# Attention output transposed by DMA, head by head, and gated in place, in a fused decoder layer on eight cores

## The chip, the cores and the metric

The kernel runs on the 8 cores of one Trainium2 chip. Every core runs the same program on its own 4 of the 32 sequences, and the cores exchange nothing. The metric is the device time of the slowest core, in microseconds (us).

A core has five engines, which run their own instruction streams and wait for one another by semaphores: TensorE (PE, matmuls; its weight loads are the rows PEld), VectorE (DVE), ScalarE (ACT), GpSimd (POOL) and SyncE (SP, which here only issues DMAs). An engine executes its stream in order, so an instruction that waits holds up all behind it.

## The reference

One decoder layer over x (32, 2048, 1024). One input projection feeds latent attention (A), a pooling mixer (B) and two gates:

```python
h = x @ w_in
x_q, x_kv, k_rope_raw, gate_a, u_pool, gate_b = jnp.split(h, splits, axis=-1)
# 512, 256, 64, 512, 512, 512 columns
q  = (rms_norm(x_q, q_norm_g) @ w_uq)      # 4 heads, 128 + 64 rotary
kv = (rms_norm(x_kv, kv_norm_g) @ w_ukv)   # 4 heads, keys 128 and values 128
o  = softmax(causal(q k^T * 192**-0.5)) @ v            # per head
y_a = o * silu(gate_a)
y_b = (trailing window mean of u - u) @ pool_w * pool_scale * silu(gate_b)
mix = concat([y_a, y_b]) @ w_out
out = layer_norm(2**0.25 * x + mix) * ln_g + ln_b
```

## The kernel before

**Tiling.** A core works through 16 groups n of 512 tokens, 4 per sequence (tg = n mod 4). Matmuls are in bf16 and accumulate in the 8 PSUM banks. x^T comes from the host in transposed form and is loaded by GpSimd's queue one group ahead; keys (`Kn`, `kdup`) and values (`Vaug`, with a column of ones that gives the softmax's denominator) stay in SBUF for the sequence.

**A group.** The input projection has 19 chunks of 128 columns (`chunk`, L312 to L319, matmuls at L317), each 8 matmuls of 128 x 512: 0 to 3 make the queries' latent, 4 and 5 that of keys and values, 6 the rotary key, then 4 of the pooled branch, 4 of gate A (`sga`, at place 11 in the order), 4 of gate B (`sgb`, at place 15). Chunks 0 to 5 of group n+1 are "early": they are computed at the end of group n. The others run in the list `MIDDLE`, mixed with the second projections. Then come the scores: step s is one block of 128 keys for one head and all 512 queries (L443, L445), with 4(tg+1) blocks a head, and the weighted values of step s-3 behind it (`weighted_values`, L404). ScalarE makes the exponentials (L562), GpSimd masks the 4 diagonal blocks of each head (L292).

**The hand-off between groups (L448 to L483).** VectorE normalises each head's output in two halves (two token tiles each) into `on` (token on the partition; L753, L755, semaphore `v_on`). The early chunks of n+1 stand beside the last score steps: chunk 0 at step 4nkb-2, chunk 4 at the last weighted values, chunk 5 after them. Then TensorE transposes `on` tile by tile (16 transposes, L462, into four PSUM banks), VectorE multiplies each tile with gate A on the way to `yT` (L774, `v_yTa`), TensorE sums the squares of the queries' latent over partitions (`ssq_q`, L375, two matmuls with ones, `p_ssq`), and runs the output projection (L480): 8 halves k, each 8 matmuls that contract over 4 head rows of `yT` and 4 rows of branch B, token tile k//2, columns half k%2. `ssq_kv` (L380, L382) stands behind k = 1. The squares are added in pairs by GpSimd first (`add_squares`, L266 to L271, semaphore `g_sq`, 3 a group). VectorE adds the residual (L793), ScalarE takes the moments (`moments`, L504), and VectorE normalises in two passes (`normalise`, L675 and L680, `v_fin`): tile 0 within the group, tiles 1 to 3 in the next group, mixed with the rotary key and the keys.

**Queues.** SyncE issues per group four residual loads, the positions of the next group and four stores (L239 to L250), each behind a semaphore. At the start GpSimd's queue issues, in this order: half of x^T, w_in chunk 0, the other half, chunks 1 to 3 in one load, the two constant matrices, chunks 4 to 6 (`XKV:U`), gate A's, gate B's, then x^T of group 1 and w_out (L255 to L282), and only then the first `add_squares`. SyncE loads w_ut (L232) once chunks 1 to 3 are there.

**The fold.** The pool weights are folded into w_in's columns of the pooled branch once, at the start (`fold_pool`, L298, matmuls at L308): it waits for pool_w, pool_scale and w_ut (`d_fold` at 48) and VectorE's scaling of them (L595). On TensorE it stands behind chunks 0 to 5, `ssq_q(0)`, `ssq_kv(0)` and chunk 6 of group 0, and ahead of all else.

```python
for tt in range(4):
    pe.wait_ge(v_on, 8 * n + 7 + tt // 2)
    if tt == 3 and n + 1 < NG:
        pe.wait_ge(a_chunk, NA * (n + 1) + 5)
    pv = banks[O_BANK[tt]][:].bitcast(BF16)[:, 0:512].rearrange("p (a b) -> p a b", a=4)
    for h in range(4):
        t = pe.transpose(out=pv[:, h, :], in_=on[:, tt, h * 128:(h + 1) * 128], identity=ident)
    t.then_inc(p_oT, 1)
```

## Time and profile before

| | |
|---|---|
| median of 3 runs | 1348.13 us (1347.55 to 1371.57) |
| the profiled execution | 1347.37 us |
| its span on the slowest core | 1346.3 us (all cores 1343.1 to 1346.3) |
| mean granted TensorE clock | 0.993 to 0.997 of full speed |
| busy: TensorE | 1285.4 us (95%) |
| busy: ScalarE, VectorE, GpSimd | 59%, 57%, 12% |
| DMA | 102.19 MB, mean 76 GB/s |

The profile shows one execution on the slowest core. Times are from the span's start. Matmuls are pipelined: the duration of one (379 ns for 128 x 512) is longer than the distance between two. Each row of a timeline gives start, duration, engine, line, operation, output and inputs, how many instructions were merged into it, and in brackets how long the engine had been idle and what ended that.

### The profile page before, as it was taken

What the parts mean: (1) busy time and instruction counts of PE and PEld (TensorE: products, weight loads), DVE (VectorE), ACT (ScalarE), POOL (GpSimd) and SP (SyncE); (2) the same over time, 40 slices, a digit from 0 to 9 for tenths busy, and PEclk for the clock granted to TensorE, in tenths of its full rate; (3) what the DMA queues carried; (4) which work ended last, traced back from release to release, by engine and by line L of the source; (5) the groups of instructions that cost most, each with busy time, mean ns of one, the idle gap of its engine ahead of it and who ended that gap; (6) DMA issues with size and microseconds to landing.
All of it is one profiled execution on the core that took longest, in us unless ns stands there. A gap on an engine that the chain in (4) does not pass through costs nothing.

```text
span 1346.3 us, 26029 instructions; the slowest of 8 cores (1343.1 to 1346.3 us)
## 1 busy us (share of the span) xinstructions
PE 1285.4 (95%) x7836; PEld 673.1 (50%) x7984; DVE 772.6 (57%) x1430; ACT 790.5 (59%) x1633; POOL 155.5 (12%) x350
## 2 busy tenths in 40 slices
PE   3899999999999999999999999999999999999995
PEld 1544545546544454544644455464554445455463
DVE  0558656383385848446267675728428674754825
ACT  1345665658645465765854556575665456566483
POOL 2010110200202030010111102020020201101000
PEclk9999999999999999999999999999999999999998
DMA  9952223040131404123023222303204141220301
GB/s 163 218 131 83 84 63 103 10 140 17 33 134 33 133 1 124 42 50 116 2 63 102 64 102 48 119 2 94 72 3 132 35 129 35 79 86 2 125 2 63
DMA packets 27925, 102.19 MB, mean 76 GB/s; under 512 B 3472, under 2 KB 3600, under 8 KB 27024
## 3 DMA queue, kind: packets, MB, share of 16 engines
q1 hardware_dynamic: 22176, 77.64, 16.9%
q0 software_dynamic: 5616, 22.87, 9.9%
q8 instruction: 71, 1.16, 0.4%
q14 instruction: 62, 0.51, 0.1%
HBM read 89.82 MB, written 33.55 MB: 92 GB/s over the span
## 4 chain that ended last, share of the span: by engine, by line
PE 88%; DVE 4%; DMA 3%; issue 3%; ACT 2%; POOL 1%; DVEq 0%; another core or an unknown queue 0%; ACTq 0%; POOLq 0%; SPq 0%
PE pb L317 36%; PE pb L480 16%; PE pb L404 9%; PE pb L445 8%; PE pb L443 7%; PE pb L347 5%; PE pb L337 2%; PE pb L341 2%; DMA w_in_bf<-w_in 1%; DMA Vaug<-w_ut 1%; ACT pT L562 1%; PE pb L462 1%; DVE qr L708 1%; DVE pws L653 1%; PE pb L308 1%
## 5 line engine op out<-in xcount | busy, mean ns | idle before, releaser
L317 PE MATMUL pb<-xT,w_in_bf 128*128 128x512 bf16 x2386 | 552.4, 381 | 25.1 <-DMA xT<-x_tr 16.0
L317 PEld LDWEIGHTS pb<-xT,w_in_bf 128*128 128x128 bf16 x2432 | 235.2, 98 | 296.8 <-issue 28.6
L562 ACT ACTIVATE pT<-pb 128x512 bf16<-128x512 f32 (+3 forms) x640 | 319.3, 534 | 50.8 <-PE pb L445 33.6
L404 PE MATMUL pb<-Vaug,pT 128*128 128x129 bf16 x2176 | 228.3, 220 | 6.5 <-POOL pT L292 5.8
L404 PEld LDWEIGHTS pb<-Vaug,pT 128*128 128x128 bf16 x2176 | 168.9, 98 | 123.9 <-issue 13.5
L480 PE MATMUL pb<-w_out_bf,yT 128*128 128x512 bf16 x1003 | 224.7, 379 | 2.3 <-DVE yT L774 1.2
L445 PE MATMUL pb<-qr,kdup 128*128 128x512 bf16 (+3 forms) x640 | 221.5, 347 | 2.8
L753 DVE RECIPROCAL rs<-pb 128x2 f32<-128x2 f32 x128 | 21.8, 171 | 328.6 <-PE pb L404 325.4
L443 PE MATMUL pb<-qn,Kn 128*128 128x512 bf16 (+3 forms) x588 | 202.4, 344 | 4.9 <-DVE qn L698 4.9
L292 POOL TENSOR_SCALAR_AFFINE_SELECT pT<-pT 128x128 bf16<-128x128 bf16 x256 | 75.9, 308 | 1024.2 <-ACT pT L562 1019.5
L480 PEld LDWEIGHTS pb<-w_out_bf,yT 128*128 128x128 bf16 x1024 | 97.8, 98 | 120.8 <-issue 7.1
L542 ACT ACTIVATE sgb<-pb 128x512 bf16<-128x512 f32 x64 | 38.2, 597 | 126.7 <-PE pb L317 114.4
L793 DVE SCALAR_TENSOR_TENSOR xres<-xres,pb 128x512 f32<-128x512 f32 x128 | 85.3, 684 | 47.4 <-PE pb L480 47.4
L347 PE MATMUL pb<-xq_bf,w_uq_bf 128*128 128x512 bf16 x377 | 90.3, 379 | 0.6
L546 ACT ACTIVATE sga<-pb 128x512 bf16<-128x512 f32 x64 | 38.2, 597 | 89.4 <-PE pb L317 89.4
L680 DVE SCALAR_TENSOR_TENSOR xres<-xres,mv,lnb_bc 128x1024 f32<-128x1024 f32 x64 | 82.2, 1284 | 9.2 <-DVE xres L675 9.2
L675 DVE SCALAR_TENSOR_TENSOR xres<-xres,mv,lng_bc 128x1024 f32<-128x1024 f32 x64 | 82.0, 1281 | 0.5
L510 ACT ACTIVATE spare<-xres,mv 128x1024 bf16<-128x1024 f32 x64 | 73.5, 1148 | 5.9
L490 ACT ACTIVATE xq_bf<-pb 128x512 bf16<-128x512 f32 x64 | 38.2, 597 | 65.4 <-PE pb L317 64.6
L443 PEld LDWEIGHTS pb<-qn,Kn 128*128 128x128 bf16 x640 | 62.7, 98 | 19.0 <-issue 5.9
L445 PEld LDWEIGHTS pb<-qr,kdup 128*128 128x128 bf16 x640 | 62.6, 98 | 8.6
L551 ACT ACTIVATE ubuf<-pb 128x512 f32<-128x512 f32 x64 | 36.3, 590 | 47.0 <-PE pb L317 47.0
(88 smaller groups left out, 1095.7 us busy)
## 6 DMA issues: line engine op xcount, KB each, us to landing
xres<-x SPq DMA_DIRECT2D x64, 512.0 KB, 7.7
out<-xres SPq DMA_DIRECT2D x64, 512.0 KB, 2.7
xT<-x_tr POOLq DMA_DIRECT2D x32, 512.0 KB, 8.1
scrX<-positions SPq DMA_DIRECT2D x16, 256.0 KB, 8.3
w_in_bf<-w_in POOLq DMA_DIRECT2D x2, 1024.0 KB, 42.6
w_out_bf<-w_out POOLq DMA_DIRECT2D x1, 2048.0 KB, 74.4
Vaug<-w_ut SPq DMA_DIRECT2D x1, 2048.0 KB, 17.8
w_in_bf<-w_in POOLq DMA_DIRECT2D x2, 768.0 KB, 23.1
```

The source lines that it names most:

```text
L292: gp.affine_select(out=block, in_=block, pattern=[[1, 128]], compare_op=ALU.is_ge, fill=0.0, base=0, channel_multiplier=-1).then_inc(g_mas ...
L317: m = pe.matmul(banks[bank][:], lhsT=w_in_bf[:, ORDER[i], kc, :], rhs=xT[:, n % 2, kc, :], start=(kc == 0), stop=(kc == 7))
L347: m = pe.matmul(banks[bank][:], lhsT=w_uq_bf[:, kc, b - 8, :], rhs=xq_bf[:, kc, :], start=(kc == 0), stop=(kc == 3))
L404: m = pe.matmul(banks[pb][:, g0:g0 + 129], lhsT=pT[:, step % 4, ql * 128:(ql + 1) * 128], rhs=Vaug[:, kb, h, :], start=(kb == 0 and ql % 2 ...
L443: pe.matmul(banks[bank][:, c0:TG], lhsT=Kn[:, h, kb * 128:(kb + 1) * 128], rhs=qn[:, h, c0:TG], start=True, stop=False)
L445: m = pe.matmul(banks[bank][:, c0:TG], lhsT=kdup[:, kb * 128:(kb + 1) * 128], rhs=qr[:, h, c0:TG], start=False, stop=True)
L480: m = pe.matmul(banks[RING[k]][:], lhsT=yT[:, c, tt * 128:(tt + 1) * 128], rhs=w_out_bf[:, c, half * 512:(half + 1) * 512], start=(c == 0) ...
L510: act.activation(out=spare[:], in_=xres[:, tt, :], func=AF.Square, bias=mv[:, tt, 0:1], scale=1.0, accum_out=mv[:, tt, 1:2]).then_inc(a_ln, 1)
L562: act.activation(out=pT[:, step % 4, c0:TG], in_=banks[s % 4][:, c0:TG], func=AF.Exp, scale=SCALE).then_inc(a_exp, 1)
L675: ve.scalar_tensor_tensor(out=xt, in0=xt, scalar=mv[:, tt, 0:1], in1=lng_bc[:], op0=ALU.add, op1=ALU.mult).then_inc(v_fin, 1)
L680: ve.scalar_tensor_tensor(out=xt, in0=xt, scalar=mv[:, tt, 1:2], in1=lnb_bc[:], op0=ALU.mult, op1=ALU.add).then_inc(v_fin, 1)
L793: ve.scalar_tensor_tensor(out=xh, in0=xh, scalar=ALPHA, in1=banks[RING[k]][:], op0=ALU.mult, op1=ALU.add, accum_out=sums[:, tt, half:half ...
```

## The change

- `on` is transposed by 16 DMAs a group, issued by SyncE as soon as half a head is normalised, from `on` into rows 0 to 3 of `yT`; each head has its own semaphore `d_oT[h]`. VectorE gates each head in `yT` itself (`gate`), head h-1 behind the normalising of head h. TensorE's transposes, their banks and `p_oT` go.
- The early chunks start one score step later, so that chunks 3, 4 and 5 stand behind the last weighted values. The output projection waits once for all four heads.
- The squares of the queries are added down to one tile by a third addition on GpSimd, and `ssq_q` is one matmul.
- w_in's first chunks come in separate loads; the loads of the gates' weights wait, on GpSimd's queue, for `d_fold`, in front of x^T of group 1, w_out and `add_squares(0)`.
- Tile 1's first normalising pass moves in front of the last residuals of its group; in the last group both passes do, and the last tile is normalised and stored in two halves.

```diff
-        d_win = [sem(f"d_win{i}") for i in range(5)]
+        d_win = [sem(f"d_win{i}") for i in range(8)]
...
-            sp.wait_ge(d_win[1], 16)
+            sp.wait_ge(d_win[3], 16)
             sp.dma_start(out=stg_ut, in_=w_ut).then_inc(d_fold, 16)
...
+                for h in range(4):
+                    for tt in range(4):
+                        if tt % 2 == 0:
+                            sp.wait_ge(v_on, 8 * n + 2 * h + tt // 2 + 1)
+                        sp.dma_start_transpose(out=yT[:, h, tt * 128:(tt + 1) * 128],
+                                               in_=on[:, tt, h * 128:(h + 1) * 128]).then_inc(d_oT[h], 16)
                 for tt in range(4):
                     sp.wait_ge(v_fin, 8 * n + 2 * tt + 2)
-                    sp.dma_start(out=out_t[n, tt], in_=xres[:, tt, :]).then_inc(d_store[tt], 16)
+                    if n == NG - 1 and tt == 3:
+                        sp.dma_start(out=out_t[n, tt][:, 0:512], in_=xres[:, tt, 0:512]).then_inc(d_store[tt], 16)
+                        sp.wait_ge(v_fin, 8 * NG + 2)
+                        sp.dma_start(out=out_t[n, tt][:, 512:1024], in_=xres[:, tt, 512:1024]).then_inc(d_store[tt], 16)
+                    else:
+                        sp.dma_start(out=out_t[n, tt], in_=xres[:, tt, :]).then_inc(d_store[tt], 16)
...
             gp.dma_start(out=xT[:, 0, 4:8, :], in_=x_tr[0, :, 4:8, :]).then_inc(d_x[0], 16)
-            gp.dma_start(out=w_in_bf[:, XQ + 1:XKV], in_=w_in[:, XQ + 1:XKV]).then_inc(d_win[1], 16)
+            for c in range(1, 4):
+                gp.dma_start(out=w_in_bf[:, XQ + c], in_=w_in[:, XQ + c]).then_inc(d_win[c], 16)
             gp.dma_start(out=mats_bf[:], in_=cst_mats).then_inc(d_mats, 16)
-            gp.dma_start(out=w_in_bf[:, XKV:U], in_=w_in[:, XKV:U]).then_inc(d_win[2], 16)
-            gp.dma_start(out=w_in_bf[:, GA:GB], in_=w_in[:, GA:GB]).then_inc(d_win[3], 16)
-            gp.dma_start(out=w_in_bf[:, GB:NCH], in_=w_in[:, GB:NCH]).then_inc(d_win[4], 16)
+            gp.dma_start(out=w_in_bf[:, XKV:KR], in_=w_in[:, XKV:KR]).then_inc(d_win[4], 16)
+            gp.dma_start(out=w_in_bf[:, KR], in_=w_in[:, KR]).then_inc(d_win[5], 16)
             gp.memset(smalls[:], 0.0).then_inc(g_small, 1)
             gp.memset(ubuf[:, :, 0:HALO], 0.0).then_inc(g_small, 1)
+
+            gp.wait_ge(d_fold, 48)
+            gp.dma_start(out=w_in_bf[:, GA:GB], in_=w_in[:, GA:GB]).then_inc(d_win[6], 16)
+            gp.dma_start(out=w_in_bf[:, GB:NCH], in_=w_in[:, GB:NCH]).then_inc(d_win[7], 16)
...
+                gp.wait_ge(g_sq, 4 * n + 2)
+                gp.tensor_tensor(out=sq_bf[:, 0, :], in0=sq_bf[:, 0, :], in1=sq_bf[:, 2, :], op=ALU.add).then_inc(g_sq, 1)
                 gp.wait_ge(a_chunk, NA * n + 6)
                 gp.tensor_tensor(out=sqkv[:, 0, :], in0=sqkv[:, 0, :], in1=sqkv[:, 1, :], op=ALU.add).then_inc(g_sq, 1)
...
-                for c in range(2):
-                    pe.wait_ge(g_sq, 3 * n + c + 1)
-                    m = pe.matmul(banks[Q_BANK][:], lhsT=ones, rhs=sq_bf[:, 2 * c, :], start=(c == 0), stop=(c == 1))
-                m.then_inc(p_ssq, 1)
+                pe.wait_ge(g_sq, 4 * n + 3)
+                pe.matmul(banks[Q_BANK][:], lhsT=ones, rhs=sq_bf[:, 0, :], start=True, stop=True).then_inc(p_ssq, 1)
...
-                    if n + 1 < NG and s >= 4 * nkb - 2:
-                        early_chunk(n + 1, s - 4 * nkb + 2)
+                    if n + 1 < NG and s >= 4 * nkb - 1:
+                        early_chunk(n + 1, s - 4 * nkb + 1)
                 if n + 1 < NG:
+                    early_chunk(n + 1, 4)
                     early_chunk(n + 1, 5)
-
-                for tt in range(4):
-                    pe.wait_ge(v_on, 8 * n + 7 + tt // 2)
-                    if tt == 3 and n + 1 < NG:
-                        pe.wait_ge(a_chunk, NA * (n + 1) + 5)
-                    pv = banks[O_BANK[tt]][:].bitcast(BF16)[:, 0:512].rearrange("p (a b) -> p a b", a=4)
-                    for h in range(4):
-                        t = pe.transpose(out=pv[:, h, :], in_=on[:, tt, h * 128:(h + 1) * 128], identity=ident)
-                    t.then_inc(p_oT, 1)
                 if n + 1 < NG:
                     ssq_q(n + 1)
...
-                    pe.wait_ge(v_yTa, 4 * n + (2, 3, 3, 4, 4, 4, 4, 4)[k])
+                    if k == 0:
+                        pe.wait_ge(v_yTa, 4 * n + 4)
                     if n + 1 < NG:
-                        if k == 4:
-                            pe.wait_ge(a_chunk, NA * (n + 1) + 6)
+                        if k in (3, 4):
+                            pe.wait_ge(a_chunk, NA * (n + 1) + k + 2)
...
+            def gate(n, h):
+                ve.wait_ge(d_oT[h], 64 * (n + 1))
+                ve.tensor_tensor(out=yT[:, h, :], in0=yT[:, h, :], in1=sga[:, h, :], op=ALU.mult).then_inc(v_yTa, 1)
+
...
                 if n > 0:
-                    finish(n - 1, 1)
+                    normalise(n - 1, 1, 1)
                 roped_key(n)
...
+                    if h > 0:
+                        gate(n, h - 1)
...
-                for tt in range(4):
-                    pv = banks[O_BANK[tt]][:].bitcast(BF16)[:, 0:512].rearrange("p (a b) -> p a b", a=4)
-                    ve.wait_ge(p_oT, 4 * n + tt + 1)
-                    ve.tensor_tensor(out=yT[:, 0:4, tt * 128:(tt + 1) * 128], in0=pv, in1=sga[:, :, tt * 128:(tt + 1) * 128],
-                                     op=ALU.mult).then_inc(v_yTa, 1)
+                gate(n, 3)
...
                     if tt == 2:
                         normalise(n, 0, 1)
-            for tt in range(1, 4):
-                finish(NG - 1, tt)
+                        normalise(n, 1, 0)
+                        if n == NG - 1:
+                            normalise(n, 1, 1)
+            finish(NG - 1, 2)
```

## Rows read from the trace of the kernel before

**Rows 1.** The page's engines: busy us, share of the span, instructions.

```profile
PE 1285.4 (95%) x7836; PEld 673.1 (50%) x7984; DVE 772.6 (57%) x1430; ACT 790.5 (59%) x1633; POOL 155.5 (12%) x350
```

**Rows 2.** The page's chain that ended last, by engine.

```profile
PE 88%; DVE 4%; DMA 3%; issue 3%; ACT 2%; POOL 1%; DVEq 0%; another core or an unknown queue 0%; ACTq 0%; POOLq 0%; SPq 0%
```

**Rows 3.** The timeline at the end of group 3: the hand-off to group 4.

```profile
352.63 1.89 PE L317 MATMUL pb<-xT,w_in_bf 128*128 128x512 bf16 x8
...
354.14 0.10 PEld L404 LDWEIGHTS pb<-Vaug,pT 128*128 128x128 bf16 x1
...
354.42 3.62 PE L317 MATMUL pb<-xT,w_in_bf 128*128 128x512 bf16 x16
...
355.03 0.42 DVE L755 TENSOR_TENSOR on<-pb,rs 128x256 bf16<-128x256 f32 x1
...
355.85 1.15 POOL L269 TENSOR_TENSOR sq_bf<-sq_bf 128x512 bf16<-128x512 bf16 x1 [2.58 <-ACT sq_bf L491]
...
357.87 1.06 PE L462 MATMUL pb<-mats_bf,on 128*128 128x128 bf16 x16
...
358.98 0.38 PE L375 MATMUL pb<-sq_bf,mats_bf 128*128 128x512 bf16 x1
...
359.27 3.61 PE L480 MATMUL pb<-w_out_bf,yT 128*128 128x512 bf16 x16
```

**Rows 4.** Groups by line: the transposes; busy us, mean ns of one, idle before.

```profile
L462 PE MATMUL pb<-mats_bf,on 128*128 128x128 bf16 x256 | 17.1, 219 | 0.9 <-DVE on L755 0.9
```

**Rows 5.** The timeline of group 0's scores: heads 0 and 2.

```profile
85.69 0.42 DVE L755 TENSOR_TENSOR on<-pb,rs 128x256 bf16<-128x256 f32 x1
...
89.01 0.39 PE L404 MATMUL pb<-Vaug,pT 128*128 128x129 bf16 x4 [0.42 <-POOL pT L292]
```

**Rows 6.** The timeline of group 3: a product in bf16 of SBUF tiles on VectorE.

```profile
340.49 1.43 DVE L768 TENSOR_TENSOR yT<-yT,sgb 128x512 bf16<-128x512 bf16 x4 [0.24 <-DVE on L755]
```

**Rows 7.** DMA issues: queue, how many, KB each, us from issue to landing.

```profile
out<-xres SPq DMA_DIRECT2D x64, 512.0 KB, 2.7
...
poolc<-pool_c SPq DMA_DIRECT2D x1, 32.0 KB, 8.3
cols<-cst_cols SPq DMA_DIRECT2D x1, 4.0 KB, 1.6
gcol<-g_cols SPq DMA_DIRECT2D x1, 3.0 KB, 2.1
```

**Rows 8.** The timeline of the start, until the fold.

```profile
6.01 1.12 POOL L279 DMA_DIRECT2D xT<-x_tr  x2
...
23.04 0.33 SPq L232 DMA_DIRECT2D Vaug<-w_ut  x1
...
23.12 6.99 PE L317 MATMUL pb<-xT,w_in_bf 128*128 128x512 bf16 x24 [3.57 <-DMA w_in_bf<-w_in]
...
30.94 3.61 PE L317 MATMUL pb<-xT,w_in_bf 128*128 128x512 bf16 x16 [0.84 <-DMA w_in_bf<-w_in]
...
40.98 0.90 DVE L595 SCALAR_TENSOR_TENSOR qn<-qn,qr 128x128 f32<-128x128 f32 x4 [24.07 <-DMA Vaug<-w_ut]
...
42.13 9.01 PE L308 MATMUL pb<-qn,Vaug 128*128 128x128 f32 x64 [2.76 <-DVE qn L595]
...
50.36 0.69 DVE L611 CAST w_in_bf<-pb 128x512 bf16<-128x512 f32 x1 [0.20 <-PE pb L308]
```

**Rows 9.** Stretches: us, busy per engine, granted clock, DMA share, GB/s.

```profile
23.00:26.50 3.50, 3.38 (x9) 1.18 (x10) 0.00 (x0) 0.00 (x0) 0.00 (x0) 0.51 1.12 204
```

**Rows 10.** The timeline of the end of the last group.

```profile
1318.97 0.42 DVE L755 TENSOR_TENSOR on<-pb,rs 128x256 bf16<-128x256 f32 x1
...
1320.69 13.76 PE L480 MATMUL pb<-w_out_bf,yT 128*128 128x512 bf16 x62 [0.54 <-DVE yT L774]
...
1334.55 0.69 DVE L793 SCALAR_TENSOR_TENSOR xres<-xres,pb 128x512 f32<-128x512 f32 x1 [0.95 <-PE pb L480]
...
1342.31 1.28 DVE L680 SCALAR_TENSOR_TENSOR xres<-xres,mv,lnb_bc 128x1024 f32<-128x1024 f32 x1 [0.54 <-DVE xres L675]
```

More of the change, by code:

```diff
@@ L47 @@
 RING = (6, 7, 3, 4, 5, 0, 1, 2)
-O_BANK = (3, 6, 7, 4)
 FOLD_BANK = (7, 3, 4, 5)
@@ L175, in build_nc @@
         d_pos = sem("d_pos")
+        d_oT = [sem(f"d_oT{h}") for h in range(4)]
         d_store = [sem(f"d_store{i}") for i in range(4)]
@@ L183, in build_nc @@
         p_pv = sem("p_pv")
-        p_oT = sem("p_oT")
         p_out = sem("p_out")
@@ L236, in sync_program @@
             sp.dma_start(out=lnb_bc[:], in_=ln_b.broadcast_to([128, 1024])).then_inc(d_ln, 16)
-            sp.wait_ge(d_win[4], 16)
+            sp.wait_ge(d_win[7], 16)
             for n in range(NG):
@@ L247, in sync_program @@
                     sp.dma_start(out=posi, in_=pos_g[n + 1:n + 2, :].broadcast_to([128, TG])).then_inc(d_pos, 16)
+                for h in range(4):
[4 more added lines that the diff above has]
+                                               in_=on[:, tt, h * 128:(h + 1) * 128]).then_inc(d_oT[h], 16)
                 for tt in range(4):
                     sp.wait_ge(v_fin, 8 * n + 2 * tt + 2)
-                    sp.dma_start(out=out_t[n, tt], in_=xres[:, tt, :]).then_inc(d_store[tt], 16)
+                    if n == NG - 1 and tt == 3:
[4 more added lines that the diff above has]
+                        sp.dma_start(out=out_t[n, tt], in_=xres[:, tt, :]).then_inc(d_store[tt], 16)
             for tt in range(4):
-                sp.wait_ge(d_store[tt], 16 * NG)
+                sp.wait_ge(d_store[tt], 16 * NG + (16 if tt == 3 else 0))
         def pool_program(gp):
@@ L312, in chunk @@
             def chunk(n, i, bank):
-                if n == 0 and i in (0, 1, 4, 11, 15):
-                    pe.wait_ge(d_win[(0, 1, 4, 11, 15).index(i)], 16)
+                if n == 0 and i in (0, 1, 2, 3, 4, 6, 11, 15):
+                    pe.wait_ge(d_win[(0, 1, 2, 3, 4, 6, 11, 15).index(i)], 16)
                 for kc in range(8):
@@ L372, in ssq_q @@
             def ssq_q(n):
-                for c in range(2):
-                    pe.wait_ge(g_sq, 3 * n + c + 1)
-                    m = pe.matmul(banks[Q_BANK][:], lhsT=ones, rhs=sq_bf[:, 2 * c, :], start=(c == 0), stop=(c == 1))
-                m.then_inc(p_ssq, 1)
+                pe.wait_ge(g_sq, 4 * n + 3)
+                pe.matmul(banks[Q_BANK][:], lhsT=ones, rhs=sq_bf[:, 0, :], start=True, stop=True).then_inc(p_ssq, 1)
             def ssq_kv(n):
-                pe.wait_ge(g_sq, 3 * n + 3)
+                pe.wait_ge(g_sq, 4 * n + 4)
                 pe.matmul(banks[KV_BANK][:], lhsT=ones, rhs=sqkv[:, 0, :], start=True, stop=True)
@@ L563, in scalar_program @@
                                    scale=SCALE).then_inc(a_exp, 1)
-                    if n + 1 < NG and s >= 4 * nkb - 2:
-                        early_chunk(n + 1, s - 4 * nkb + 2)
+                    if n + 1 < NG and s >= 4 * nkb - 1:
+                        early_chunk(n + 1, s - 4 * nkb + 1)
                 if n + 1 < NG:
-                    for i in range(2, EARLY):
+                    for i in range(1, EARLY):
                         early_chunk(n + 1, i)
@@ L798, in vector_program @@
                         normalise(n, 0, 1)
-            for tt in range(1, 4):
-                finish(NG - 1, tt)
+                        normalise(n, 1, 0)
+                        if n == NG - 1:
+                            normalise(n, 1, 1)
+            finish(NG - 1, 2)
+            ve.wait_ge(a_ln, 16 * NG)
+            for half in range(2):
+                cs = slice(half * 512, (half + 1) * 512)
+                xt = xres[:, 3, cs]
+                ve.scalar_tensor_tensor(out=xt, in0=xt, scalar=mv[:, 3, 0:1], in1=lng_bc[:, cs], op0=ALU.add,
+                                        op1=ALU.mult).then_inc(v_fin, 1)
+                ve.wait_ge(v_fin, 8 * NG - 1 + 2 * half)
+                ve.scalar_tensor_tensor(out=xt, in0=xt, scalar=mv[:, 3, 1:2], in1=lnb_bc[:, cs], op0=ALU.mult,
+                                        op1=ALU.add).then_inc(v_fin, 1)
         sync_program(nc.sync)
```

## The prediction

> **What bounds the kernel now.** I read the page first: TensorE is busy 95% of the span and the chain of work that ended last lies on it for 88% [rows 1, 2]. So a microsecond counts only if TensorE issues or waits for it, and other engines count where TensorE waits for them. Three places are left to look at: the start (before TensorE runs densely), the hand-off between two groups of 512 tokens (16 groups, 15 hand-offs), and the end. For these I read the timeline.
>
> The hand-off is in [rows 3], for group 3. The last weighted values start at 354.14. Input chunks 4 and 5 run from 354.42 (16 matmuls in 3.62 less the tail of the last, that is 1.73 a chunk); VectorE normalises the last half head meanwhile, done at 355.03 + 0.42 = 355.45. Then come 16 transposes on TensorE (357.87 to 358.98) and two matmuls of the squares, and the output projection starts at 359.27. TensorE waits for nothing here except some tenths. The time that this change can take away is therefore what TensorE executes: 1.1 us of transposes a group and one matmul of the squares, 0.22. The view of groups by line has the transposes as 256 in all [rows 4]; the modelled 219 ns of one is its length in the pipeline, in [rows 3] the 16 go by in 1.1 us. Upper bound of the gain: 1.3 x 15 = 20 us, 1.5%. Faster by over 2% (about what a measurement of this kernel can tell from no change) is out of reach whatever the DMAs do.
>
> **The hand-off, part by part.** New order on TensorE: no chunk beside the last-but-one score step; chunks 0 to 3 after the four weighted values of the diagonal, then 4, 5, one ssq matmul, the projection. Count from the start of chunk 3 (352.63 in the trace).
>
> - Before: the projection starts at +6.64.
> - After, by TensorE's own work: chunks 3, 4, 5 are 3 x 1.73 = 5.19, ssq_q 0.22, issue 0.1: +5.5.
> - But ssq_q now waits for a third addition on GpSimd. In the trace the second addition runs from 355.85, so it ends at +4.37; the third costs 1.15 more and about 0.1 for its wait: +5.62. The matmul can start at +5.75 and the projection at +6.0. So 0.55 of the 1.3 saved turns into a wait for GpSimd. The squares of keys, queued behind it, are needed only after two projection halves (3.5 us later) and stay covered.
> - Chunk 3 itself starts later: the last weighted values now precede it (0.1) and the first diagonal step has lost the chunk that covered its mask. In groups with few key blocks such a step makes TensorE wait 0.42 [rows 5]; in long groups the steps are long enough for the mask. I take 0.15 where there are 8 or more key blocks, 0.35 in the four groups with 4.
> - Result if the DMAs are in time: 6.64 - 6.0 - 0.15 = 0.49 in 11 hand-offs, 0.3 in 4: 5.4 + 1.2 = **6.6 us gained**.
>
> **Are the DMAs in time?** From the last half head on (ready at 355.45, which moves up with its chunk to about +1.5) SyncE issues two transposes, they land, VectorE gates head 3, TensorE starts. The gate is a bf16 product of 128 x 512; four such take 1.43 [rows 6], so 0.36, with two semaphore steps 0.6. The projection can start at +6.0, so the landing of the second transpose must come by +5.4: a budget of 5.4 - 1.5 = 3.9 us. Call X the time that it takes. The trace holds no transpose by DMA. From below: a 4 KB load lands 1.6 us after its issue, one of 3 KB after 2.1 [rows 7], with an issue slot of 0.33 [rows 8] in front: X = 2.0. From above: poolc, 128 rows of 256 bytes, the very shape of a transpose's source, takes 8.3 [rows 7]: X = 8.7; but it is read from HBM in the first microseconds, beside a megabyte of x and the weights, while at the hand-off nothing else is under way on the DMA engines (loads of x^T are issued only after the last GpSimd addition, residual loads have landed). 512 KB stored from SBUF take 2.7 [rows 7], and a transpose starts in SBUF as well: I take 2.7 plus 0.8 for two issues, **X = 3.5**, within the budget by 0.4. Each microsecond beyond 3.9 costs 15 us at the hand-offs.
>
> A rule speaks against this. The Trainium skill, page "VectorE: DVE Perf Modes", section "The three transpose paths", gives 1309 ns for a 128 x 128 bf16 transpose through the DMA crossbar and 390 ns on TensorE, and advises TensorE where a PSUM destination will do. Of the second figure the trace shows 66 ns (1.06 us for 16 [rows 3]), so its isolated prices aren't those of a stream here. Were 1309 ns the spacing of the DMAs, 16 of them would take 21 us a group. The sum above doesn't use it.
>
> What waits behind the new waits: on SyncE the transposes stand behind the positions' load (issued long before head 0 ends), and in front of the stores, which wait for later work anyway. On VectorE gate(h-1) stands behind head h's normalising and in front of head h+1's; TensorE's chunk 0 and the weighted values of h+2 need those banks. In groups of 4 key blocks the four heads together last some 17 us, so a late transpose of head 0 delays head 2 by some tenths; with X = 3.5 I count nothing. Gates 0 to 2 and the earlier half of normalise(1) lie in VectorE's idle time (57% busy [rows 1]); the residual of the last quarter comes 1.3 us later, and the banks it frees are asked for only after five chunks (8.6 us).
>
> **The start.** [Rows 8]: TensorE folds the pool weights from 42.13 to 51.1, released by VectorE at 40.98, which waited for w_ut (issued 23.04, landed 40.9). The chunks of w_in for keys and rotary key had landed at 30.9. Now the gates' weights (4 MB from HBM) are held back until w_ut has landed. Estimate of that: w_ut moved at 2.1 MB / 17.8 us = 118 GB/s beside 190 of the other queue (1.5 MB from 23.0 to 30.9); from 30.9 on it has both, 308: by 30.9 it has 0.93 MB, the other 1.17 MB take 3.8 us, T = 34.7 instead of 40.9. That is 6.2 us earlier. But GpSimd waits for the same semaphore, and behind that wait on its queue stand two loads of the gates' weights, two of x^T, one of w_out (two take 1.12 [rows 8], so five some 2.9) and then the additions of squares (4 of 1.15 [rows 3] with their waits = 4.7), which group 0 had long done while waiting. TensorE's ssq_q, ssq_kv and the rotary chunk stand ahead of the fold. So the fold starts not at T + 1.2 but after: 2.9 + 4.7 + 0.7 (both ssq) + 1.9 (rotary chunk) = T + 10.2. TensorE has idled some 9 us before; after 3.57 us of idling [rows 8] the trace grants it 0.51 of its clock, the level of 1.2 GHz, for 3.5 us [rows 9]. This toll was in the old fold too (9.0 us for 8 blocks, where the later ones stand 0.69 + 0.20 = 0.89 apart [rows 8], 7.1 in all), so I keep it once: rotary chunk plus fold 1.7 + 7.1 + 1.8 = 10.6. Fold ends at T + 2.9 + 4.7 + 0.7 + 10.6 = T + 18.9 = 53.6, before 51.1: **2.5 us lost**. With T = 33 it is 0.8 lost, with T = 38 it is 5.8; it turns into a gain only if T is under 32.2. Chunks 1 to 3 arriving one by one buy nothing, since the fold waits for T.
>
> **The end.** In group 15 no chunk covers the transposes. [Rows 10]: last half head ready at 1318.97 + 0.42 = 1319.39, projection from 1320.69. Now it starts at 1319.39 + 3.5 + 0.6 = 1323.5: +2.8. TensorE has then idled about 5 us, so I add the toll of [rows 9], 8 matmuls at 0.43 instead of 0.22: +1.7. After the projection: tile 1's normalising moves in front of the last two residuals. From the old row of 1334.55: these end at about 1336.9 (was 1335.2), tile 2 takes 2 x 1.28 + 0.2 to 1339.6, tile 3 four halves of 0.69 with two waits to 1342.7, where it ended at 1342.31 + 1.28 = 1343.6; the last store is half as large, some 0.5 less: -1.4. In all **+3.1**.
>
> **Sum**, against the profiled execution, 1347.4 us (span 1346.3): -6.6 + 2.5 + 3.1 = -1.0, so 1346.4; the median of the runs is 0.8 above that execution, so **1347 us**.
>
> **Rivals.**
> - *A, the sum above* (X up to 3.9): 1347, its own range 1342 to 1352. Chance 0.50.
> - *B, the landing takes the place of the transposes*: X between 3.9 and 5.6, TensorE waits for the last gate in all 15 hand-offs. At X = 4.8: 0.9 x 15 + 1.3 at the end = +15, 1362. For it: two issues, a landing and a gate in series, and only 0.4 us of margin. Against: the 2.7 us of a store sixteen times as large. Chance 0.22.
> - *C, slower by over 2%*: one mechanism, DMA transposes follow each other on the queue slower than heads of 4 key blocks finish. There 16 must go through in some 16.5 us (from head 0's first half, 85.69 + 0.42 in group 0 [rows 5], to the last gate at about 102.5); at d us each they are late by 16d - 16.5 in four groups, and the last pair alone has X = 0.1 + 2d + 2.1. The cost, 4(16d - 16.5) + 16(2d + 2.2 - 3.9), reaches the 29 us that are missing to 2% at d = 1.3; a little past it, at 1.4, the time is 1388. For it: a transpose writes 2-byte elements across partitions, of which the trace has no row, and poolc's 8.3 us would give 1425 even with no queueing. Against: issue slots of 0.33 us and 512 KB landed in 2.7. The 1309 ns of the Trainium skill's page "VectorE: DVE Perf Modes", section "The three transpose paths", as d would put the kernel just on that point. Chance 0.16.
> - *D, the start gains*: GpSimd's additions run ahead of the fold in time after all or T is near 31; the fold then starts at T + 1.2, 6.2 us early instead of 2.5 late: 1338. Against: program order on GpSimd's queue. Chance 0.12.
>
> The range goes from D's 1338 to 1369 (B with X = 5.3): A, nearly all of B and half of D. Over 2% faster 0.01, within 2% 0.83, over 2% slower 0.16.
>
> **What would show it.** The start: additions of squares after the w_ut landing, at about 38, fold from 45. Hand-off: TensorE waits for GpSimd's addition by about half a microsecond, not for the gate; if it waits for VectorE's gate and that for a DMA, B. SyncE's issues of transposes spaced over 0.6 us and VectorE waiting at gates 0 to 2 in groups 0, 4, 8, 12: C. End: projection 2.8 us later and slow in its first matmuls. I am wrong outright if X is far from 3.5, since nothing in the trace measures it.

## The result, and the profile after

The changed kernel takes 1388.0 us (median of 10 runs), the kernel before 1347.9: the ratio is 1.029, with a 95% interval of 1.028 to 1.030. The profiled execution has a span of 1386.2 us on its slowest core, 39.9 more than before; the other seven cores end between 1378.9 and 1381.9. The time lies outside the predicted range of 1338 to 1369 and next to the 1388 that rival C gives for d = 1.4. Most kernels here, the one before too, have executions in which the cores of one die or of both show a lower granted clock and the time is 1% to 19% longer; the intervals and the ranges of times below are, where nothing else is said, of the others.

The page of the changed kernel, engines and chain, against [rows 1, 2]:

```profile
PE 1285.2 (93%) x7567; PEld 660.3 (48%) x7712; DVE 786.1 (57%) x1432; ACT 789.5 (57%) x1633; POOL 175.0 (13%) x369
...
PE 76%; SPq 8%; DMA 5%; DVE 5%; issue 3%; POOL 2%; ACT 2%; DVEq 0%; ACTq 0%; POOLq 0%
```

TensorE's busy time has not moved; it idles 40 us more. That the sum is the same hides two changes: the 256 transposes (17.1 us busy [rows 4]) are gone from it, and the input chunks and the output projections fill 11.9 us more (558.7 against 552.4, 230.3 against 224.7), at a mean granted clock of 0.980 on this core against 0.994. SyncE's queue, which wasn't on the chain before, holds 8% of it. The DMA issues, with their number, KB each and the median us from issue to landing:

```profile
yT<-on SPq DMA_TRANSPOSE x256, 2.3
Vaug<-w_ut SPq DMA_DIRECT2D x1, 2048.0 KB, 13.2
```

The waits of TensorE (their sum, their number, the longest, in us), first after the change, then, behind the dots, two of the kernel before:

```profile
PE pb L488 <- DVE yT L721: 19.0, 9, 7.5
PE pb L391 <- POOL sq_bf L286: 16.9, 16, 9.7
PE pb L334 <- DMA xT<-x_tr: 16.8, 1, 16.8
PE pb L334 <- DVE on L767: 10.4, 4, 3.0
...
PE pb L480 <- DVE yT L774: 1.2, 4, 0.5
PE pb L317 <- DVE on L755: 1.2, 4, 0.3
```

The wait for x^T at the start was there before (16.0 us). One of the others is new: the ssq matmul (L391) waits for the third addition, 9.7 us of its 16.9 at the start. Two have grown: the projection (L488) waits 19.0 us for the gate (L721), where it waited 1.2 for VectorE's product before, and in four places an input chunk (L334) waits for the normalising in `on`, 10.4 us against 1.2.

The timeline of group 0, which has 4 key blocks a head:

```profile
92.02 20.80 SPq L252 DMA_TRANSPOSE yT<-on  x16
...
99.22 0.43 DVE L721 TENSOR_TENSOR yT<-yT,sga 128x512 bf16<-128x512 bf16 x1 [3.94 <-DMA yT<-on]
...
100.40 2.60 PE L334 MATMUL pb<-xT,w_in_bf 128*128 128x512 bf16 x8 [2.57 <-DVE on L767]
...
103.85 0.42 DVE L721 TENSOR_TENSOR yT<-yT,sga 128x512 bf16<-128x512 bf16 x1 [2.73 <-DMA yT<-on]
...
114.01 0.42 DVE L721 TENSOR_TENSOR yT<-yT,sga 128x512 bf16<-128x512 bf16 x1 [1.58 <-DMA yT<-on]
...
114.58 3.61 PE L488 MATMUL pb<-w_out_bf,yT 128*128 128x512 bf16 x15 [0.62 <-DVE yT L721]
```

The first line is the finding: 16 transposes fill SyncE's queue back to back for 20.8 us, 1.30 each. (SyncE's rows merge instructions over waits too; here each of the 16 starts within 0.15 us of the end of the one before.) The gate of head 0 waits 3.94 us for its four; it stands on VectorE ahead of head 2's normalising, so TensorE's chunk 0, which wants head 2's bank, waits 2.57 us. The next stretches show what the wait does to the clock (0.66 of full speed after it):

```profile
92.00:100.00 8.00, 3.97 (x39) 2.81 (x40) 2.47 (x9) 3.41 (x11) 3.08 (x12) 1.00 0.11 24
100.00:105.00 5.00, 4.38 (x15) 2.02 (x17) 1.77 (x6) 1.09 (x2) 0.00 (x0) 0.66 0.13 26
```

The DMA engines are busy for 0.11 to 0.13 of this time: what is full is the issuing, not the transfer.

The hand-off of group 3, which has 16 key blocks, against [rows 3]:

```profile
363.83 5.34 PE L334 MATMUL pb<-xT,w_in_bf 128*128 128x512 bf16 x24
...
364.44 0.42 DVE L767 TENSOR_TENSOR on<-pb,rs 128x256 bf16<-128x256 f32 x1
...
368.34 1.15 POOL L286 TENSOR_TENSOR sq_bf<-sq_bf 128x512 bf16<-128x512 bf16 x1
368.51 1.27 DVE L721 TENSOR_TENSOR yT<-yT,sga 128x512 bf16<-128x512 bf16 x1 [3.04 <-DMA yT<-on]
...
369.64 0.38 PE L391 MATMUL pb<-sq_bf,mats_bf 128*128 128x512 bf16 x1 [0.46 <-POOL sq_bf L286]
...
369.92 2.10 PE L488 MATMUL pb<-w_out_bf,yT 128*128 128x512 bf16 x9
```

Here it goes nearly as forecast: `on` is ready at 364.86, the gate starts at 368.51, so X is 3.65; TensorE's ssq matmul waits 0.46 us for GpSimd. But the gate, beside the third addition, takes 1.27 us where the prediction had 0.36; it ends at 369.78, 0.14 before the projection starts, so the margin of the landing is used up.

Where the 39.9 us are, from the starts of the 16 output projections in the two timelines (first at 103.56 and 114.58, last at 1320.69 and 1358.88):

| stretch | after minus before, us |
|---|---|
| start, until TensorE's work after the fold (58.21 against 52.30) | +5.9 |
| the four groups with 4 key blocks a head (0, 4, 8, 12) | +5.1, +6.4, +5.5, +6.1 = +23.1 |
| the four with 8 | +0.4, -0.2, +1.6, +2.1 = +3.9 |
| the four with 12 | -0.4, +0.8, -0.4, +1.4 = +1.4 |
| the three with 16 that hand over | -0.4, -0.3, -0.4 = -1.0 |
| the last group, until its projection, and from there to the end | +4.9, +1.7 = +6.6 |

The start and the end of the changed kernel:

```profile
37.47 0.90 DVE L603 SCALAR_TENSOR_TENSOR qn<-qn,qr 128x128 f32<-128x128 f32 x4 [19.73 <-DMA Vaug<-w_ut]
37.91 0.53 POOL L278 DMA_DIRECT2D w_in_bf<-w_in  x1 [31.23 <-DMA Vaug<-w_ut]
...
44.28 0.59 PE L391 MATMUL pb<-sq_bf,mats_bf 128*128 128x512 bf16 x1 [9.71 <-POOL sq_bf L286]
...
49.28 7.76 PE L325 MATMUL pb<-qn,Vaug 128*128 128x128 f32 x64
...
1358.31 0.42 DVE L721 TENSOR_TENSOR yT<-yT,sga 128x512 bf16<-128x512 bf16 x1 [4.99 <-DMA yT<-on]
...
1358.88 3.57 PE L488 MATMUL pb<-w_out_bf,yT 128*128 128x512 bf16 x8 [7.51 <-DVE yT L721]
```

w_ut lands at 37.4 (40.9 before), yet the fold starts at 49.28 (42.13): TensorE idles 9.71 us until GpSimd, which had waited 31 us for w_ut, has added the squares. At the end TensorE idles 7.51 us, and its next 8 matmuls take 3.57 us, one every 0.43 us where [rows 3] have 16 in 3.61.

### The profile page after: what moved, and what is told of

It is laid out like the page before. It is cut to its first block, busy times and chain, and to the rows that moved or that the text cites. A ratio compares the mean times of both kernels' runs of the same rounds, so it can differ in the third digit from the quotient of the medians.

```text
span 1386.2 us, 25723 instructions; the slowest of 8 cores (1378.9 to 1386.2 us)
## 1 busy us (share of the span) xinstructions
PE 1285.2 (93%) x7567; PEld 660.3 (48%) x7712; DVE 786.1 (57%) x1432; ACT 789.5 (57%) x1633; POOL 175.0 (13%) x369
## 4 chain that ended last, share of the span: by engine, by line
PE 76%; SPq 8%; DMA 5%; DVE 5%; issue 3%; POOL 2%; ACT 2%; DVEq 0%; ACTq 0%; POOLq 0%
PE pb L334 28%; PE pb L488 16%; SPq L252 8%; PE pb L419 8%; PE pb L460 7%; PE pb L458 6%; PE pb L364 5%; DMA yT<-on 2%; PE pb L354 2%; PE pb L358 2%; DMA w_in_bf<-w_in 1%; DMA Vaug<-w_ut 1%; ACT pT L570 1%; DVE qr L716 1%; DVE pws L661 1%
## 5 line engine op out<-in xcount | busy, mean ns | idle before, releaser
L334 PE MATMUL pb<-xT,w_in_bf 128*128 128x512 bf16 x2388 | 558.7, 384 | 34.7 <-DMA xT<-x_tr 16.8
L334 PEld LDWEIGHTS pb<-xT,w_in_bf 128*128 128x128 bf16 x2432 | 237.2, 99 | 313.9 <-issue 45.9
L488 PE MATMUL pb<-w_out_bf,yT 128*128 128x512 bf16 x1003 | 230.3, 386 | 20.3 <-DVE yT L721 19.0
L488 PEld LDWEIGHTS pb<-w_out_bf,yT 128*128 128x128 bf16 x1024 | 99.4, 99 | 140.9 <-issue 30.7
L554 ACT ACTIVATE sga<-pb 128x512 bf16<-128x512 f32 x64 | 38.2, 597 | 89.5 <-PE pb L334 89.5
L721 DVE TENSOR_TENSOR yT<-yT,sga 128x512 bf16<-128x512 bf16 x64 | 34.1, 532 | 91.4 <-DMA yT<-on 88.0
## 6 DMA issues: line engine op xcount, KB each, us to landing
Vaug<-w_ut SPq DMA_DIRECT2D x1, 2048.0 KB, 13.2
```

The costliest lines, as they stand in the source:

```text
L334: m = pe.matmul(banks[bank][:], lhsT=w_in_bf[:, ORDER[i], kc, :], rhs=xT[:, n % 2, kc, :], start=(kc == 0), stop=(kc == 7))
L488: m = pe.matmul(banks[RING[k]][:], lhsT=yT[:, c, tt * 128:(tt + 1) * 128], rhs=w_out_bf[:, c, half * 512:(half + 1) * 512], start=(c == 0) ...
```

## The experiments

**What fills the queue.** Theory P: a DMA transpose occupies SyncE's queue for 1.3 us whatever it carries. Theory Q: the cost goes by bytes. The first kernel halves the number of instructions at the same bytes, the second doubles it. For the first, `on` is also laid out head by head, and VectorE writes it so.

Run e1_pair:

```diff
-                    for tt in range(4):
-                        if tt % 2 == 0:
-                            sp.wait_ge(v_on, 8 * n + 2 * h + tt // 2 + 1)
-                        sp.dma_start_transpose(out=yT[:, h, tt * 128:(tt + 1) * 128],
-                                               in_=on[:, tt, h * 128:(h + 1) * 128]).then_inc(d_oT[h], 16)
+                    for half in range(2):
+                        sp.wait_ge(v_on, 8 * n + 2 * h + half + 1)
+                        sp.dma_start_transpose(out=yT[:, h, half * 256:(half + 1) * 256].rearrange("p (t r) -> p t r", t=2),
+                                               in_=on[:, h, half * 256:(half + 1) * 256]).then_inc(d_oT[h], 16)
```

> The changed kernel with `on` laid out head by head and one DMA transpose for each half head (256 columns) in place of two of 128: 8 instructions a group in place of 16, the same bytes. Theory P (an instruction occupies SyncE's queue for 1.3 us whatever it carries): 8 x 1.3 = 10.4 us fits into the 16.5 us of a group with 4 key blocks, the backlog of 23 us in groups 0, 4, 8, 12 and of 4 in groups 1, 5, 9, 13 goes, the start (+5.9) and the end (+5) stay: about 1353 us. Rival Q (the cost goes by bytes, 2.6 us for one of twice the size): the queue is as full as before, 1388 within 3.

Measured: 1351.1 us, ratio to the kernel before 1.0018 (1.0006 to 1.0031). The timeline of SyncE in groups 0 and 15:

```profile
91.08 13.36 SPq L251 DMA_TRANSPOSE yT<-on  x8
...
1318.50 2.41 SPq L251 DMA_TRANSPOSE yT<-on  x2
```

Its DMA issues:

```profile
yT<-on SPq DMA_TRANSPOSE x128, 2.3
```

Two instructions of twice the size take 2.41 us, 1.2 each, and land after the same 2.3 (the row of group 0 has waits for VectorE in it, so it doesn't give a price). 37 of the 40 us are gone. The groups with 4 key blocks now take 66.98 us from projection to projection where the kernel before takes 67.3 and the changed one 73. P holds, Q falls.

Run e2_rows64:

```diff
-                        sp.dma_start_transpose(out=yT[:, h, tt * 128:(tt + 1) * 128],
-                                               in_=on[:, tt, h * 128:(h + 1) * 128]).then_inc(d_oT[h], 16)
+                        for r in range(0, 128, 64):
+                            sp.dma_start_transpose(out=yT[:, h, tt * 128 + r:tt * 128 + r + 64],
+                                                   in_=on[r:r + 64, tt, h * 128:(h + 1) * 128]).then_inc(d_oT[h], 16)
```

> The changed kernel with each DMA transpose cut into two of 64 rows: 32 instructions a group, the same bytes. Theory P (1.3 us per instruction): 42 us a group, which is longer than the scores of groups with 4, 8 and nearly 12 key blocks, about 1388 + 83 + 60 + 20 = 1550 us. Rival Q (cost by bytes, 0.65 us each): 1388 within 5, issues spaced by 0.65.

Measured: 1669 us, one run. The timeline of the end of group 3:

```profile
418.94 17.42 SPq L253 DMA_TRANSPOSE yT<-on  x13
...
441.60 0.42 DVE L722 TENSOR_TENSOR yT<-yT,sga 128x512 bf16<-128x512 bf16 x1 [13.88 <-DMA yT<-on]
...
442.17 1.44 PE L489 MATMUL pb<-w_out_bf,yT 128*128 128x512 bf16 x3 [10.31 <-DVE yT L722]
```

13 instructions of half the size in 17.42 us: 1.34 each. Again the mechanism is P's. The size was put 120 us too low. I had counted nothing for groups with 16 key blocks, but there 8 instructions a head (10.7 us) are longer than a head too (9.7 us, from one head's `on` to the next), and the last ones are late by 10 us; from projection to projection these four groups take some 46 us more than in the changed kernel. Those with 8 and 12 key blocks cost about 30 and 40 us more than I had put, and the mean granted clock falls to 0.90.

**The start.** Run e3_old_start (w_in's loads, and the waits for them, as in the kernel before; the rest as changed):

```diff
-            for c in range(1, 4):
-                gp.dma_start(out=w_in_bf[:, XQ + c], in_=w_in[:, XQ + c]).then_inc(d_win[c], 16)
+            gp.dma_start(out=w_in_bf[:, XQ + 1:XKV], in_=w_in[:, XQ + 1:XKV]).then_inc(d_win[1], 16)
...
-            gp.wait_ge(d_fold, 48)
             gp.dma_start(out=w_in_bf[:, GA:GB], in_=w_in[:, GA:GB]).then_inc(d_win[3], 16)
```

> The changed kernel with the loads of w_in in the order of the kernel before; the rest as changed. Theory: the start costs 5.9 us (TensorE's work after the fold begins at 58.21 in the changed kernel, at 52.30 before) and nothing later takes it back: 1382. Rival: the later groups wait for something that hides it: 1388.

Measured: 1386.5, 1394.9 and 1403.7 us, and three times 1504.6 to 1575.6, too far apart to tell 1382 from 1388. But in the profiled execution (1504.6 us) cores 0 to 3 have a granted clock of 0.983 to 0.987, where the changed kernel's have 0.980 to 0.983, and on them TensorE's work after the fold begins at 49.8 to 53.4 and the first projection at 105.8 to 110.2; the same four cores of the changed kernel have 55.3 to 58.5 and 111.7 to 115.1. So the old order of loads gives the start 5.5 us back on average. The question was also put another way, the start alone in the kernel before:

Run g1_start_only:

```diff
+            for c in range(1, 4):
+                gp.dma_start(out=w_in_bf[:, XQ + c], in_=w_in[:, XQ + c]).then_inc(d_win[c], 16)
...
+            gp.wait_ge(d_fold, 48)
+            gp.dma_start(out=w_in_bf[:, GA:GB], in_=w_in[:, GA:GB]).then_inc(d_win[6], 16)
```

> The kernel before with only the start of the change: w_in's loads in the new order, the gates' weights behind the landing of w_ut on GpSimd's queue, the additions behind that. The squares are added as before (three additions). Theory: TensorE's work after the fold begins about 5 us later (57.0 to 58.2 against 52.30), nothing later takes it back: 1348 + 5 = 1353. Rival: the loss in the changed kernel came from elsewhere and the earlier w_ut gains its 3.5 us: 1345.

Measured: 1351.7 us, ratio 1.0029 (1.0017 to 1.0041), 3.9 us slower. The timeline of its start:

```profile
42.69 0.58 PE L384 MATMUL pb<-pws,mats_bf 128*128 128x512 bf16 x1 [1.62 <-POOL pws L275]
...
46.58 7.58 PE L312 MATMUL pb<-qn,Vaug 128*128 128x128 f32 x64
...
55.32 1.02 PE L321 MATMUL pb<-xT,w_in_bf 128*128 128x512 bf16 x4 [1.16 <-DVE w_in_bf L615]
```

The work after the fold starts 3.0 us later than before (w_ut landed at 36.0 here, and one addition fewer stands in front), the last projection starts 3.2 us later, so nothing takes it back. In the profiled execution the last projection's first 3.4 us also run at 0.50 of the clock, which those of the kernel before don't; that is the rest, some 1.6 us.

Run e4_adds_first:

```diff
+            add_squares(0)
             gp.wait_ge(d_fold, 48)
             gp.dma_start(out=w_in_bf[:, GA:GB], in_=w_in[:, GA:GB]).then_inc(d_win[6], 16)
...
                     gp.dma_start(out=w_out_bf[:], in_=w_out).then_inc(d_wout, 16)
-                    add_squares(0)
```

> The changed kernel with GpSimd's first additions of squares in front of its wait for w_ut instead of behind it. Theory: the new loading order brings w_ut 3.5 us earlier (37.4 against 40.9) and only the additions behind the wait turn this into a loss; the fold then starts at 38.7, 3.4 us earlier than in the kernel before, and gate A's weights arrive about when needed: 1388 - 9 = 1379. Rival: the fold is held back by the landing alone, or gate A's weights, now asked for at 38, come too late by what is won: 1385 or more.

Measured: 1378.0 to 1384.3 us (three runs), ratio 1.025 (1.021 to 1.029). The timeline:

```profile
40.86 7.31 PE L325 MATMUL pb<-qn,Vaug 128*128 128x128 f32 x64
...
49.11 7.07 PE L334 MATMUL pb<-xT,w_in_bf 128*128 128x512 bf16 x32 [0.94 <-DVE w_in_bf L619]
...
93.33 3.57 PE L334 MATMUL pb<-xT,w_in_bf 128*128 128x512 bf16 x8 [4.29 <-DVE on L767]
```

The order on GpSimd's queue was the cause of the loss at the start: with the additions first, the work after the fold begins at 49.11, 9.1 us earlier than in the changed kernel. But the total fell by some 5 us (1383.0 in the middle) and not by 9: a new wait of 4.29 us stands in group 0, the first projection comes 6.8 us earlier (107.77 against 114.58) and the last one 3.1 (1355.80 against 1358.88).

**The repairs together.** Run f2_last_pe is e1_pair with the additions first and the last group's output transposed on TensorE:

```diff
-                for h in range(4):
+                for h in range(4 if n < NG - 1 else 0):
                     for half in range(2):
...
+                else:
+                    for tt in range(4):
+                        pe.wait_ge(v_on, 8 * n + 7 + tt // 2)
+                        pv = banks[O_BANK[tt]][:].bitcast(BF16)[:, 0:512].rearrange("p (a b) -> p a b", a=4)
+                        for h in range(4):
+                            t = pe.transpose(out=pv[:, h, :], in_=on[:, h, tt * 128:(tt + 1) * 128], identity=ident)
+                        t.then_inc(p_oT, 1)
```

> The changed kernel with three repairs: one transpose by DMA for each half head, the additions of squares in front of GpSimd's wait, and the last group's output transposed on TensorE as before. Theory: from 1351.1 with half-head transposes alone, -9.1 at the start, and at the end -2.0 for the projection's later start and -2.6 for its 13 matmuls at half the clock: 1337.5. Rival: 16 transposes and their product cost as much in the last group as the landing, and the clock falls anyway: 1342.

Measured: 1343.6 to 1346.0 us, ratio 0.998 (1.0006, with 0.996 to 1.005, if three executions of 1359 to 1360 us are counted in). That is 6 us or so less than e1_pair where 14 were expected. The last projection comes 87.19 us after the one before, where e1_pair takes 89.47 and the kernel before 87.41, so the end does what it should. The start does not: TensorE's work after the fold begins at 48.63 instead of 57.06, and yet the first projection starts at 108.59, where e1_pair has it at 108.58. The view by stretches in group 0:

```profile
80.00:85.00 5.00, 3.76 (x38) 2.69 (x38) 1.86 (x7) 2.41 (x7) 1.75 (x7) 1.00 1.00 259
85.00:90.00 5.00, 2.34 (x25) 1.52 (x22) 0.71 (x3) 2.16 (x7) 2.13 (x8) 1.00 0.88 85
90.00:95.00 5.00, 0.80 (x2) 0.29 (x3) 1.52 (x5) 0.00 (x0) 0.00 (x0) 0.76 0.32 29
```

The timeline of the same time:

```profile
82.74 3.60 SPq L253 DMA_TRANSPOSE yT<-on  x1
...
93.02 0.42 DVE L730 TENSOR_TENSOR yT<-yT,sga 128x512 bf16<-128x512 bf16 x1 [7.03 <-DMA yT<-on]
...
94.20 3.57 PE L335 MATMUL pb<-xT,w_in_bf 128*128 128x512 bf16 x8 [5.64 <-DVE on L776]
```

The DMA engines (their share is the last figure but one in each line) are still full with the residual loads, w_out and the positions until about 90 (w_out lands at 86.7, the last residual at 89.5, the positions at 90.3; x^T of group 1 has landed before). The first transpose, issued at 82.74, lands only 9.9 us later; its issue alone lasts 3.60 us, and the gate behind it waits 7.03. The earlier start runs into the same traffic and is given back.

Run f3_ssq2 adds one more repair, the two matmuls of the squares in place of the third addition:

```diff
-                gp.wait_ge(g_sq, 4 * n + 2)
-                gp.tensor_tensor(out=sq_bf[:, 0, :], in0=sq_bf[:, 0, :], in1=sq_bf[:, 2, :], op=ALU.add).then_inc(g_sq, 1)
...
+                for c in range(2):
+                    pe.wait_ge(g_sq, 3 * n + c + 1)
+                    m = pe.matmul(banks[Q_BANK][:], lhsT=ones, rhs=sq_bf[:, 2 * c, :], start=(c == 0), stop=(c == 1))
```

> The kernel of the run before it in this list (half-head transposes, additions first, last group on TensorE), but the squares of the queries summed by two matmuls as in the kernel before, without the third addition on GpSimd. Theory: TensorE's wait of 0.46 us for the third addition in each hand-off goes and 0.22 of matmul comes back; the last gate ends 1.3 us before the projection, so nothing else holds it: 15 x 0.25 = 3.7 us less, 1334. Rival: the landing is next in line and takes the 0.25 back: 1337.5.

Measured: 1337.9 us, ratio 0.9926 (0.9911 to 0.9940). The hand-off of group 3:

```profile
354.63 5.34 PE L333 MATMUL pb<-xT,w_in_bf 128*128 128x512 bf16 x24
...
359.81 0.59 PE L391 MATMUL pb<-sq_bf,mats_bf 128*128 128x512 bf16 x2
...
360.24 2.10 PE L497 MATMUL pb<-w_out_bf,yT 128*128 128x512 bf16 x9
```

From chunk 3 to the projection it is now 5.61 us, against 6.09 in the changed kernel and 6.64 before [rows 3]; the 14 hand-offs from the first projection to the last sum to 1204.9 us against f2_last_pe's 1211.8, 0.49 each, twice what was expected. TensorE runs through without a wait. The 0.46 us of the wait had been too small a measure: it counts from the modelled end of a matmul, and from chunk 3 to the ssq matmul it was 5.81 us in the changed kernel and is 5.18 here, 0.63 less, of which the second matmul takes 0.22 back. And in the groups with 4 key blocks, which gain 0.8 us, f2_last_pe had the projection waiting for the last gate too, as e1_pair has it in this line of group 8; there the gate stands behind two of VectorE's products with gate B, which take 1.39 and 1.37 us beside the second and the third addition instead of 0.42:

```profile
752.25 3.61 PE L487 MATMUL pb<-w_out_bf,yT 128*128 128x512 bf16 x16 [0.24 <-DVE yT L720]
```

Run h1_group0_pe takes the DMA transposes out of group 0 as well:

```diff
-                for h in range(4 if n < NG - 1 else 0):
+                for h in range(4 if 0 < n < NG - 1 else 0):
...
-                else:
+                if n in (0, NG - 1):
                     for tt in range(4):
```

> The kernel of run f3_ssq2 with group 0 transposed on TensorE too, so that DMA transposes stand only in groups 1 to 14. Theory: the start's gain of 9 us (TensorE's work after the fold from 48.6 against 57.1) was given back inside group 0, because its first transposes queue behind the bulk loads still under way (DMA engines busy 1.00 to 85 us, 0.88 to 90 us; the first gate waits 7 us); without them the first projection starts at 103.56 - 3.7 = 99.9 instead of 107.0, and the time falls from 1337.9 to 1331. Rival: the first group waits for something else that the loads delay (w_out, x^T of group 1, gates' weights), and the time stays at 1337.

Measured: 1333.8 to 1334.1 us (three runs), ratio 0.9894 (0.987 to 0.992). The first projection starts at 99.28 instead of 107.04, so the cause of the wait in group 0 was the transposes behind the loads; w_out and x^T were there in time. About half of these 7.8 us reaches the total, 3.6 between the two profiled executions. 2.5 us are lost between the first projection and the last, nearly all in the groups with 4 key blocks, which take 66.75 to 67.06 us here and 66.16 in f3_ssq2 (on the other cores at least 66.67 against 66.2 at most): in group 8 the issue of head 0's second transpose lasts 2.31 us here (1.17 there) and lands after 3.44, the gate behind it holds up the next head's normalising, and an input chunk waits 0.78 us for that. About one transpose a group has such a long issue in every run; which one it hits decides the cost, and why it is long no run here tests. The other 1.6 us are the last projection, whose first 3.4 us run at 0.51 of the clock here.

Run g2_start_adds_tail and its repetition g3_pe_repeat keep every transpose on TensorE and take only the start, with the additions first, and the end of the change:

```diff
+            add_squares(0)
+            gp.wait_ge(d_fold, 48)
+            gp.dma_start(out=w_in_bf[:, GA:GB], in_=w_in[:, GA:GB]).then_inc(d_win[6], 16)
...
-            for tt in range(1, 4):
-                finish(NG - 1, tt)
+                        normalise(n, 1, 0)
+                        if n == NG - 1:
+                            normalise(n, 1, 1)
+            finish(NG - 1, 2)
```

> The kernel before (transposes on TensorE) with two parts of the change: the new order of w_in's loads, with the additions of squares in front of GpSimd's wait, and the end (tile 1 normalised ahead of the last residuals, last tile in two halves). Theory: -3.2 at the start, as with the additions first in the changed kernel (after the fold at 49.1 against 52.3), and -1.2 at the end: 1343.5. Rival: the tile moved ahead delays the next group's work on ScalarE and gives it back in each hand-off: 1347 or more.

> The kernel of run g2_start_adds_tail once more, on the chip of the run beside it: all transposes on TensorE, the start with additions first, the new end. It says what DMA transposes are worth where they are hidden: run h1_group0_pe differs from it by the hand-offs of groups 1 to 14 alone. Theory: 1343.5 here, and 14 x 0.85 = 12 us between the two. Rival: the earlier figure was off and the two are within 3 us.

Measured: 0.9976 (0.9961 to 0.9990) and, on another chip, 0.9948 (0.9931 to 0.9965) of the kernel before; the profiled execution of the repetition takes 1340.8 us, its first projection starts at 98.19, 5.4 us earlier than before, and from projection to projection a group of 16 key blocks takes 95.65 us (95.66 before), so tile 1's normalising costs nothing there. Between this kernel and h1_group0_pe, run on the same chip, lie 6.7 us in the profiled executions (1340.8 and 1334.1): that is what the transposes by DMA, with the new order of the chunks, are worth where they are hidden. From first to last projection it is 1216.9 against 1207.5 us, 9.4 us or 0.67 a hand-off; the rest is lost outside, 1.1 us by the later first projection (99.28) and 1.6 by the clock in the last. The expected 12 was too much.

## Why the prediction was wrong, point by point

- **The bound and the ceiling** held. TensorE is the bound, and the ceiling of 20 us for the hand-offs wasn't reached by any version; h1_group0_pe has 9.4 of it. Of its 14 us against the kernel before the rest comes from the start and the end.
- **The hand-off where the landing is hidden** held in the main. Forecast 0.49 us gained; measured 0.3 to 0.4 in groups of 16 key blocks, and in all groups of e1_pair (66.98 against 67.3, 84.70 against 85.1, 95.25 against 95.66). The wait for the third addition was forecast at 0.55; it is 0.46 in the trace's brackets and 0.63 from start to start. X for the last pair was forecast at 3.5 and is 3.65. The gate was forecast at 0.36 and took 1.27 beside the third addition, which the prediction didn't see; that cost little (0.4 us in the groups with 4 key blocks of e1_pair, nothing to speak of in group 3) only because TensorE waited for that addition anyway.
- **The step that failed** is the price of an issue: "2.7 plus 0.8 for two issues", from a slot of 0.33 us of ordinary DMAs [rows 8], and with it the sentence on groups of 4 key blocks, "with X = 3.5 I count nothing". A transpose holds the queue for 1.30 us. X came out nearly right by luck: it is one full issue of 1.3 and a landing of 2.3, and the landing is shorter than the 2.7 that I took from the stores by nearly what the issue is longer. 16 issues are 20.8 us, the heads of 4 key blocks leave about 16.5, and the queue is late in those groups (+23.1 us), in part still in those with 8 (+3.9) and by 1.9 us in the last. In e1_pair, with 8 issues a group, all of this but the forecast landing at the end is gone, and that is what shows the cause.
- **Rival C** named the mechanism, the place and the point from which it decides (d = 1.3), and was given 0.16. Its formula gives 1346.4 + 4 x 4.3 + 16 x 0.9 = 1378 for d = 1.3; two thirds of what is missing to 1387 is the start (3.4 us) and the end (2.6 us). That the sum of 1378 lies near the measured time is partly luck, as its two terms err in opposite directions. Its second term was wrong: the last pair's X is d + 2.3 and not 2d + 2.2, 3.65 and not 4.8, in groups that are not backed up, so it cost nothing there. Its first was too small, 4.3 a group where 5.1 to 6.4 were measured, which I put down to the late transpose delaying VectorE's next head and TensorE's chunk 0 (2.57 us in group 0) and the clock falling behind that (the stretch from 100 to 105); no run takes the two apart. The Trainium skill, page "VectorE: DVE Perf Modes", section "The three transpose paths", gives 1309 ns for a DMA crossbar transpose of 128 x 128, and the trace agrees: 20.80 us for 16. The prediction had worked out these 21 us and left them out of its sum, because the Trainium skill's figure for TensorE in the same section, 390 ns, was far from the 66 ns of this stream; that said nothing on the figure for the DMA. e1_pair and e2_rows64 show that here it is a price by instruction and not by size.
- **The start**: right in every link (the wait on GpSimd's queue, the additions behind it, TensorE's fold behind those), too small in size: +2.5 forecast, +5.9 measured. 2.7 of the missing 3.4 us are T: w_ut landed at 37.4 and not at 34.7, since it was issued 1.15 later and took 13.2 us to land where the estimate had 11.7. That the gain of a repaired start would be given back behind the loads was in no rival.
- **The end**: +3.1 forecast, +6.6 measured. X was 5.6 and not 3.5 (`on` ready at 1352.71, the gate at 1358.31), since the first half's two transposes still held the queue until 1354.6; and 13 matmuls, not 8, ran at half the clock, 2.8 us and not 1.7. After the projection the new order gained about what was forecast.

## What to carry to other kernels

Before work moves to a queue, ask what one instruction of that kind holds the issuing engine for, multiply it by their number in the shortest stage, and compare that with the stage: a landing that is hidden says nothing on a queue that is full. Put more into each instruction (256 columns cost the same 1.2 us as 128 here), and leave the stages without cover, the first beside bulk loads and the last, to the engine that had the work. And when a load is put behind a semaphore, look at what else stands behind it on that queue: five loads to issue and four additions of 1.15 us cost more than the earlier load brought.
